# Weights and states of a hybrid decoder step laid out block by block by the host, on eight cores

## The chip, the cores and the metric

The kernel runs on the 8 cores of one Trainium2 chip. Each core works alone on its share of the batch (one prompt sequence of 2048 tokens and 16 of the 128 sample sequences of 8 tokens), with all weights. Time is device microseconds of the slowest core, from one launch. The rearrangement of arrays on the host, before and behind the launch, is outside the metric. Differences of under about 1% can't be told from no change here.

## The reference, cut to what matters

Two sub-layers. The mixer works with parallel head groups: an HGRN2 gated linear recurrence (state of 128x128 for each of 4 heads) and a chunked gMLP-style spatial gate. Behind it stands a SwiGLU feed-forward layer (FFN). Both are wrapped by RMSNorm and by shift, scale and gate from a conditioning vector:

```
mod = silu(c) @ w_ada + b_ada                      # six sections of 1024 columns
h   = rmsnorm(x) * (1 + sc1) + sh1
zq, zf, zi, zu, zv, zg = columns of h @ w_in       # 3072 columns in all
oa, s_new = hgrn2(zq, zf, zi, zg, s0);  ob, v_rows = chunk_mlp(zu, zv)
x   = x + g1 * rmsnorm(concat(oa, ob) @ w_out)
h2  = rmsnorm(x) * (1 + sc2) + sh2
x   = x + g2 * rmsnorm((silu(h2 @ w_gate) * (h2 @ w_up)) @ w_down)
```

D_MODEL is 1024, the FFN has 2816 columns. Prompts start from a zero state. Samples start from `state_hgrn`, and the updated states of both go out. All arrays are float32 in memory; weights are rounded to bfloat16 on the way into SBUF.

## The kernel before

Each engine has a program written by hand, and the semaphores in `Events` order them. TensorE follows the list `PE_ORDER` (lines 105 to 170).

**Setup.** `w_ada` sections 1 and 0 come as four transfers of 512 columns (`load_ada`, L1386, into the tiles wO, wO, qk and hT). Then `w_in` comes: the F and Q columns as two pairs of heads each (`load_pair` in GpSimd's program, L1535), then I, V, U and G as 512 columns each (`load_cols`, L1538). GpSimd (POOL) issues all of these, since they convert float32 to bfloat16. SyncE (SP) loads the prompt's tokens, 128 rows to a tile, in groups of four tiles (`load_group`, L1648), the matrix of the spatial gate (`wspat`, L1710) and two broadcast rows of `vecs` (L1714). TensorE transposes group "0" ("trc", L655), multiplies the sections with the conditioning vector ("ada", `project`, L465), then makes f and q for four heads of group 1 (`by_head`, L496), then zi, zv, zu and zg for four token tiles (`by_token`, L465), with the transposes of token group "1" between zu and zg. Tile group "1" is loaded by SP behind the first zi; it has to be squared (ScalarE, ACT), given a root (POOL) and scaled (VectorE, DVE, L1034) before TensorE transposes it.

**Rounds 8 to 24.** In each round one token tile goes through the recurrence and the spatial gate. SP transposes the keys (`ktok`, L1688) and the mixed output (`oabT`, L1695) by DMA. TensorE takes `ktok` for the state step (L533) and `oabT` for the product with `w_out` (L465). The rest of `w_ada` comes as 16 quarters of 256 columns (`load_quarter`, L1391), issued up to round 13, and `w_out` as one transfer (L1559) between the quarters of the setup.

**Rounds 21 to 24** carry the 16 sample sequences as well. SP loads the state of sequence j (`load_s0`, L1675) into one of four slots; ACT casts it (L855), TensorE multiplies (L560, L566), DVE updates the slot in place, and SP stores it (`store_s0`, L1679). Sequence j+3 is loaded only when the store of j-1 has landed. Between them TensorE runs the first units of the FFN.

**FFN.** `w_gate` and `w_up` come as 22 blocks of 128 columns each, once for each of two halves of the tokens, 88 transfers over a ring of 8 slots (`blocks_upto`, L1530). A slot is filled again when TensorE is through with it. `w_down` comes as 22 transfers of 128 full rows (L1606). Behind the last gate/up unit of a half TensorE runs `down` (L633).

**Layout before.** Every weight lies in memory as the reference has it, with rows of 1024 to 6144 columns. A transfer of n columns takes, for each of 128 partitions, 8 pieces of n float32 from rows 128 apart. So a block is 1024 pieces of 512 bytes, a quarter or a pair 1024 of 1 KB, a `w_ada` chunk or a `load_cols` 1024 of 2 KB, and `w_out` 1024 of 4 KB (as read; they are written at half of that). `w_down` is 128 pieces of 4 KB a transfer. A state is 512 pieces of 512 bytes, read and written alike.

Of the kernel before, what the change touches and what calls it, by code (L numbers as in the profile page):

```python
# [28 lines left out]
WCOL = [512, 0, 1024, 2560, 1536, 2048]  # L29
# [147 lines left out]
def build_nc():  # L177
# [12 lines left out]
    wada_v = w_ada.rearrange("(kc p) n -> p kc n", p=128)  # L190
    win_v = w_in.rearrange("(kc p) n -> p kc n", p=128)
    wout_v = w_out.rearrange("(kc p) n -> p kc n", p=128)
    wg_v = w_gate.rearrange("(kc p) n -> p kc n", p=128)
    wu_v = w_up.rearrange("(kc p) n -> p kc n", p=128)
# [5 lines left out]
    with ExitStack() as es:  # L200
# [79 lines left out]
        wI_f = wI[:].rearrange("p a k n -> p (a k n)")  # L280
        actS = [t[:].bitcast(BF16) for t in (kb, gv, tg)]
# [163 lines left out]
        def pe_program(e):  # L445
# [926 lines left out]
        def pool_program(e):  # L1372
# [145 lines left out]
            def blocks_upto(n):  # L1518

                while blk_next[0] < min(n, len(BLOCKS)):  # L1520
# [9 lines left out]
                    e.dma_start(out=ring[k % NRING].rearrange("p (k n) -> p k n", k=8), in_=(wg_v if w == "gate" else wu_v)[:, :, j * 128:(j + 1) * 128]).then_inc(*l_blk[k % NRING].at((sg_, j, w)))  # L1530
# [19 lines left out]
            for i in (1, 2, 3, 4):  # L1550
# [91 lines left out]
        def sp_program(e):  # L1642
# [26 lines left out]
            def load_s0(j):  # L1669
# [40 lines left out]
            e.dma_start(out=wsraw.rearrange("p (h s) -> p h s", h=4), in_=wspat.rearrange("h t s -> t h s")).then_inc(*l_ws.at(0))  # L1710
# [57 lines left out]
            e.dma_start(out=o_sp.rearrange("h k v -> k h v"), in_=Sst[:].rearrange("p (h v) -> p h v", h=4)).then_inc(*s_sp.at(0))  # L1768
# [95 lines left out]
```

## Time and profile before

| what | us |
|---|---|
| median of 3 runs, slowest core | 947.29 |
| lowest and highest run | 941.27, 950.42 |
| span of the profiled execution, slowest core (core 0) | 944.7 |
| span of the quickest core (core 1) in it | 929.7 |

The page gives the span of the profiled execution, from the first to the last instruction. Its whole time is not shown apart; the median of the runs is 2.6 us above this span. PE is busy for 842.6 us (89%), DVE for 418.6, POOL for 401.9 and ACT for 297.4. Of the packets of the 16 DMA engines 124,848 are of POOL's queue (`software_dynamic`, 49.82 MB, 48.1% of the engines' span) and 73,106 of SP's (`hardware_dynamic`, 72.89 MB, 29.0%). MB are counted as written: the bfloat16 side of a converting transfer. A share can pass 100% where packets of an engine overlap.

### The profile page before, as it was taken

To read this page: it belongs to the slowest core of one execution; us is meant where nothing else is said; L and a number is where in the kernel's file an instruction comes from. 1 tells how busy PE (TensorE), PEld (TensorE's weight loads), DVE (VectorE), ACT (ScalarE), POOL (GpSimd) and SP (SyncE) were. 2 spreads that over 40 slices of the span, in tenths; PEclk is the share of its full clock that TensorE was granted. 3 is DMA by queue.
4 is the path that set the end of the run, shared out by engine and by line. 5 is a ranking of instruction groups with operands and counts; after the bars stand their busy time and mean duration, and the time that the engine had idled before them with its cause. 6 is when DMAs were issued, how large, how long until landed. Compare 5 with 4: busy or idle time off the path is not lost.

```text
span 944.7 us, 15187 instructions; the slowest of 8 cores (929.7 to 944.7 us)
## 1 busy us (share of the span) xinstructions
PE 842.6 (89%) x4750; PEld 421.9 (45%) x4836; DVE 418.6 (44%) x630; ACT 297.4 (31%) x614; POOL 401.9 (43%) x456
## 2 busy tenths in 40 slices
PE   0479879999899896778889999999999999999995
PEld 0334434554454464334344444444455555554442
DVE  1176356876989976777441422133322222211111
ACT  3145543446457455323222311112111111110110
POOL 4213545766768779535233552143422222202233
PEclk9988877888999999899999999999999999999998
DMA  9999994699544349979999499946587777701332
GB/s 177 153 152 200 131 207 62 124 172 170 117 106 169 85 79 194 201 185 208 195 191 154 66 146 157 140 122 182 182 110 68 67 68 68 67 1 45 113 111 89
DMA packets 198031, 123.69 MB, mean 131 GB/s; under 512 B 134449, under 2 KB 180657, under 8 KB 197954
## 3 DMA queue, kind: packets, MB, share of 16 engines
q0 software_dynamic: 124848, 49.82, 48.1%
q1 hardware_dynamic: 73106, 72.89, 29.0%
q8 instruction: 42, 0.69, 0.3%
q14 instruction: 35, 0.29, 0.1%
HBM read 139.86 MB, written 22.81 MB: 172 GB/s over the span
## 4 chain that ended last, share of the span: by engine, by line
PE 69%; DMA 12%; DVE 7%; issue 6%; POOL 2%; SPq 2%; ACT 2%; POOLq 0%; DVEq 0%; ACTq 0%
PE pp L465 45%; PE pp L633 17%; DMA wI<-w_in 4%; PE pp L496 3%; DMA o_ss<-gv 2%; DMA xa<-xp 2%; DVE xa L1034 1%; DMA oabT<-oab 1%; PE pp L655 1%; DMA o_ss<-Gbc 1%; PE pp L589 1%; DMA gv<-s 1%; DVE Pi L1104 1%; DVE Sst L1150 1%; DVE Pb L1082 1%
## 5 line engine op out<-in xcount | busy, mean ns | idle before, releaser
L465 PE MATMUL pp<-hT,qk 128*128 128x512 bf16 x855 | 200.1, 386 | 7.0 <-DVE wI L1244 3.3
L465 PE MATMUL pp<-wI,hT 128*128 128x512 bf16 x506 | 131.9, 420 | 6.7 <-DMA wI<-w_in 4.6
L465 PEld LDWEIGHTS pp<-hT,qk 128*128 128x128 bf16 x880 | 85.7, 99 | 106.6 <-issue 13.2
L728 ACT ACTIVATE junk<-pp 128x128 bf16<-128x128 f32 (+1 forms) x102 | 53.5, 524 | 203.9 <-PE pp L633 132.5
L1508 POOL TENSOR_TENSOR xr<-mt,xr 128x1024 f32<-128x1024 f32 x34 | 82.6, 2430 | 40.4 <-DVE mt L1212 33.9
L1212 DVE SCALAR_TENSOR_TENSOR mt<-pp,rm,Gbc 128x1024 f32<-128x1024 f32 x34 | 42.5, 1251 | 124.2 <-POOL rm L1405 124.1
L465 PEld LDWEIGHTS pp<-wI,hT 128*128 128x128 bf16 x512 | 53.9, 106 | 79.8 <-issue 54.4
L1244 DVE TENSOR_TENSOR wI<-Pi,pp 128x512 bf16<-128x512 f32 x45 | 30.9, 687 | 127.0 <-ACT Pi L884 127.0
L1244 DVE TENSOR_TENSOR wI<-Pb,pp 128x512 bf16<-128x512 f32 x43 | 29.6, 688 | 122.0 <-ACT Pb L884 122.0
L1530 POOL DMA_DIRECT2D qk<-w_gate x33 | 30.2, 914 | 123.4 <-PE pp L465 123.4
L465 PE MATMUL pp<-wO,oabT 128*128 128x512 bf16 x266 | 68.0, 413 | 8.7 <-DMA oabT<-oab 8.0
L884 ACT ACTIVATE Pi<-pp 128x512 f32<-128x512 f32 (+1 forms) x55 | 29.6, 538 | 128.0 <-PE pp L465 128.0
L1403 POOL TENSOR_SCALAR rm<-ssm 128x1 f32<-128x1 f32 x34 | 8.1, 237 | 141.8 <-ACT junk L728 141.0
L633 PE MATMUL pp<-vx,wI 128*128 128x512 bf16 x282 | 67.1, 379 | 0.3
L496 PE MATMUL pp<-hT,wI 128*128 128x512 bf16 x237 | 64.1, 422 | 2.2 <-issue 0.4
L884 ACT ACTIVATE Pb<-pp 128x512 f32<-128x512 f32 (+1 forms) x55 | 29.0, 526 | 116.6 <-PE pp L465 116.6
L633 PE MATMUL pp<-wO,wI 128*128 128x512 bf16 x251 | 59.9, 379 | 0.3
L1104 DVE RECIPROCAL Pi<-Pb 128x512 f32<-128x512 f32 x17 | 56.9, 3345 | 0.0
L655 PE MATMUL pp<-ident,xa 128*128 128x128 f32 x160 | 26.0, 321 | 26.5 <-DVE xa L1034 20.2
L465 PEld LDWEIGHTS pp<-wO,oabT 128*128 128x128 bf16 x272 | 27.9, 105 | 43.1 <-issue 24.8
L633 PEld LDWEIGHTS pp<-vx,wI 128*128 128x128 bf16 x288 | 28.2, 98 | 34.0
L465 PE MATMUL pp<-hT,vst 128*128 128x512 bf16 x172 | 41.4, 379 | 0.2
(256 smaller groups left out, 1282.3 us busy)
## 6 DMA issues: line engine op xcount, KB each, us to landing
x1d<-xr SPq DMA_DIRECT2D x17, 512.0 KB, 4.2
xr<-x1d SPq DMA_DIRECT2D x17, 512.0 KB, 3.4
qk<-w_gate POOLq DMA_DIRECT2D x33, 256.0 KB, 7.1
xa<-xp SPq DMA_DIRECT2D x16, 512.0 KB, 10.7
xr<-xp SPq DMA_DIRECT2D x16, 512.0 KB, 6.8
xa<-x1d SPq DMA_DIRECT2D x16, 512.0 KB, 5.5
yp<-xr SPq DMA_DIRECT2D x16, 512.0 KB, 2.6
qk<-w_up POOLq DMA_DIRECT2D x22, 256.0 KB, 8.4
```

Of the source, the lines that this page charges most:

```text
L465: i_ = e.matmul(out, lhsT=lhs(kc), rhs=rhs(kc), start=(kc == 0), stop=(kc == 7))
L496: i_ = e.matmul(out, lhsT=wI[:, kind, kc, h * 128:(h + 1) * 128], rhs=hT[:, buf_of(g), kc, :], start=(kc == 0), stop=(kc == 7))
L589: i_ = e.matmul(pp[3][:, half * 512:(half + 1) * 512], lhsT=(selP if n % 2 == 0 else selS)[:], rhs=grow[n][0:17, half * 512:(half + 1) * 5 ...
L633: i_ = e.matmul(pr[:, half * 512:(half + 1) * 512], lhsT=act_at(j, part, c0, 128), rhs=wd_at[j][:, half * 512:(half + 1) * 512], start=(j ...
L655: i_ = e.transpose(out=out[:, t * 128:(t + 1) * 128], in_=xa[:, t, c * 128:(c + 1) * 128], identity=ident[:])
L728: e.activation(out=junk[:, 0:n], in_=src, func=AF.Square, scale=scale, accum_out=acc).then_inc(*out_ev[0].at(out_ev[1]))
L884: e.activation(out=tf[n % 2][:, 0:w], in_=bank(fills["gu", u][0][0])[:, 0:w], func=AF.Silu).then_inc(*e_si.at(u))
L1104: e.reciprocal(out=Pi[:], in_=Pb[:]).then_inc(*e_Pi.at((g, h)))
L1212: e.scalar_tensor_tensor(out=mt[:], in0=pr[:, :], scalar=rm[:, 0:1], in1=Gbc[:, smp, :], op0=ALU.mult, op1=ALU.mult).then_inc(*e_mt.at((ki ...
L1244: e.tensor_tensor(out=act_at(u[1], u[2], 0, n), in0=tf[k % 2][:, 0:n], in1=bank(fills["gu", u][0][1])[:, 0:n], op=ALU.mult).then_inc(*e_ac ...
L1508: e.tensor_tensor(out=xr[:, b, :], in0=mt[:], in1=xr[:, b, :], op=ALU.add).then_inc(*(e_x1 if kind == "m" else e_y).at(i))
L1530: e.dma_start(out=ring[k % NRING].rearrange("p (k n) -> p k n", k=8), in_=(wg_v if w == "gate" else wu_v)[:, :, j * 128:(j + 1) * 128]).th ...
```

## The change

The host rearranges the arrays so that what one transfer brings to a partition lies in one run: `w_ada` as 24 quarters [128, 2048], `w_in` as six kinds [128, 4096] (F and Q by pairs of heads), `w_out` [128, 8192], `w_gate` and `w_up` as 22 blocks [128, 1024], `wspat` [128, 512], and the states [16, 128, 512], in and out. The number of transfers, their order, their queues, their waits and their bytes stay as they are. TensorE's reads follow the new place of a column within the tiles: `ada` and `by_head` index differently, with as many matmuls of the same shapes.

```
-    w_ada = din("w_ada", [D, 6 * D]); w_in = din("w_in", [D, 3072]); w_out = din("w_out", [D, D])
-    w_gate = din("w_gate", [D, DFF]); w_up = din("w_up", [D, DFF]); w_down = din("w_down", [DFF, D])
+    w_ada = din("w_ada", [24, 128, 2048]); w_in = din("w_in", [6, 128, 4096]); w_out = din("w_out", [128, 8 * D])
+    w_gate = din("w_gate", [NJ, 128, D]); w_up = din("w_up", [NJ, 128, D]); w_down = din("w_down", [DFF, D])
...
+        wI_k = lambda kind: wI_f[:, kind * 4096:(kind + 1) * 4096]
+        head_w = lambda kind, h, kc: wI_k(kind)[:, (h // 2) * 2048 + kc * 256 + (h % 2) * 128:(h // 2) * 2048 + kc * 256 + (h % 2) * 128 + 128]
...
-                    i_ = e.matmul(out, lhsT=wI[:, kind, kc, h * 128:(h + 1) * 128], rhs=hT[:, buf_of(g), kc, :], start=(kc == 0), stop=(kc == 7))
+                    i_ = e.matmul(out, lhsT=head_w(kind, h, kc), rhs=hT[:, buf_of(g), kc, :], start=(kc == 0), stop=(kc == 7))
...
-                e.dma_start(out=ada_at[ch].rearrange("p (k n) -> p k n", k=8), in_=wada_v[:, :, ch * 512:(ch + 1) * 512]).then_inc(*l_ada[ch // 2].at(ch % 2))
+                e.dma_start(out=ada_at[ch].rearrange("p (q n) -> p q n", q=2), in_=w_ada[2 * ch:2 * ch + 2].rearrange("q p n -> p q n")).then_inc(*l_ada[ch // 2].at(ch % 2))
...
-                e.dma_start(out=adq_at[n].rearrange("p (k n) -> p k n", k=8), in_=wada_v[:, :, c0:c0 + 256]).then_inc(*l_adq[n % 5].at((sec, k)))
+                e.dma_start(out=adq_at[n], in_=w_ada[sec * 4 + k]).then_inc(*l_adq[n % 5].at((sec, k)))
...
-                    e.dma_start(out=ring[k % NRING].rearrange("p (k n) -> p k n", k=8), in_=(wg_v if w == "gate" else wu_v)[:, :, j * 128:(j + 1) * 128]).then_inc(*l_blk[k % NRING].at((sg_, j, w)))
+                    e.dma_start(out=ring[k % NRING], in_=(w_gate if w == "gate" else w_up)[j]).then_inc(*l_blk[k % NRING].at((sg_, j, w)))
...
-                e.dma_start(out=wI[:, kind, :, p * 256:(p + 1) * 256], in_=win_v[:, :, WCOL[kind] + p * 256:WCOL[kind] + (p + 1) * 256]).then_inc(*l_win[kind, p].at(0))
+                e.dma_start(out=wI_k(kind)[:, p * 2048:(p + 1) * 2048], in_=w_in[kind, :, p * 2048:(p + 1) * 2048]).then_inc(*l_win[kind, p].at(0))
...
-                e.dma_start(out=wI[:, k], in_=win_v[:, :, WCOL[k]:WCOL[k] + 512]).then_inc(*l_win[k].at(0))
+                e.dma_start(out=wI_k(k), in_=w_in[k]).then_inc(*l_win[k].at(0))
...
-                    e.dma_start(out=wO[:].rearrange("p (k n) -> p k n", k=8), in_=wout_v).then_inc(*l_wo.at(0))
+                    e.dma_start(out=wO[:].rearrange("p (k n) -> p k n", k=4), in_=w_out.rearrange("p (k n) -> p k n", k=4)).then_inc(*l_wo.at(0))
...
-                e.dma_start(out=s0slot[j % 4].rearrange("p (h v) -> p h v", h=4), in_=s0[j].rearrange("h k v -> k h v")).then_inc(*l_s0[j % 4].at(j // 4))
+                e.dma_start(out=s0slot[j % 4], in_=s0[j]).then_inc(*l_s0[j % 4].at(j // 4))
...
-                e.dma_start(out=o_ss[j].rearrange("h k v -> k h v"), in_=s0slot[j % 4].rearrange("p (h v) -> p h v", h=4)).then_inc(*s_ss[j % 4].at(j // 4))
+                e.dma_start(out=o_ss[j], in_=s0slot[j % 4]).then_inc(*s_ss[j % 4].at(j // 4))
```

The loads of `wspat` (L1710) and the store of the prompt's state (L1768) change in the same way; `w_down` stays.

## Rows read from the trace of the kernel before

**Rows 1.** Page, part 2: packets of all DMA queues, by size.
```profile
DMA packets 198031, 123.69 MB, mean 131 GB/s; under 512 B 134449, under 2 KB 180657, under 8 KB 197954
```

**Rows 2.** Waits, whole span, PE: us in total, times, longest us.
```profile
PE pp L560 <- ACT hSb L855: 8.1, 5, 2.0
PE pp L465 <- DMA oabT<-oab: 8.0, 1, 8.0
...
PE pp L533 <- DMA ktok<-kf: 5.3, 1, 5.3
...
PE pp L465 <- DMA wI<-w_in: 4.6, 1, 4.6
...
PE pp L465 <- DMA hT<-w_ada: 4.2, 1, 4.2
```

**Rows 3.** Busy time by stretch: us, then PE, PEld, DVE, ACT, POOL; PEclk, DMA share, GB/s.
```profile
400.00:480.00 80.00, 65.92 (x401) 32.23 (x408) 47.78 (x79) 21.77 (x49) 31.66 (x35) 0.95 1.16 207
...
560.00:680.00 120.00, 119.42 (x547) 54.41 (x556) 32.01 (x32) 23.57 (x41) 41.86 (x45) 1.00 0.86 158
```

**Rows 4.** Busy time of PE in two stretches: us, PE busy, PEclk, DMA, GB/s.
```profile
67.70:72.90 5.20, 5.12 (x13) 0.50 1.14 167
...
379.00:384.00 5.00, 4.86 (x13) 0.55 1.81 161
```

**Rows 5.** Timeline, 6 to 123 us: start us, us, engine, line, op.
```profile
6.17 0.91 POOL L1386 DMA_DIRECT2D hT<-w_ada  x1
...
27.33 0.89 POOL L1535 DMA_DIRECT2D wI<-w_in  x1 [15.58 <-issue]
...
49.04 10.31 PE L496 MATMUL pp<-hT,wI 128*128 128x512 bf16 x47 [0.21 <-ACT hT L767]
...
67.78 2.72 PE L465 MATMUL pp<-wI,hT 128*128 128x512 bf16 x6 [4.57 <-DMA wI<-w_in]
...
96.02 4.50 PE L655 MATMUL pp<-ident,xa 128*128 128x128 f32 x32
...
107.69 1.43 SPq L1688 DMA_TRANSPOSE ktok<-kf  x1
...
122.09 0.58 PE L533 MATMUL pp<-vx,ktok 128*128 128x128 bf16 x4 [5.35 <-DMA ktok<-kf]
```

**Rows 6.** DMA issues, whole span: count, KB each as written, median us to landing.
```profile
wO<-w_out POOLq DMA_DIRECT2D x1, 2048.0 KB, 23.4
...
o_ss<-Gbc SPq DMA_DIRECT2D x8, 256.0 KB, 8.2
...
hT<-w_ada POOLq DMA_DIRECT2D x1, 1024.0 KB, 35.6
...
oabT<-oab SPq DMA_TRANSPOSE x17, 4.8
```

**Rows 7.** Queue rows of 690:740, 229:262, 14:34, 860:930, 113:121 (two), 430:475 (two): packets, MB, share.
```profile
q0 software_dynamic: 14560, 3.67, 79.4%
...
q0 software_dynamic: 3120, 1.57, 38.5%
...
q0 software_dynamic: 3306, 3.34, 115.5%
...
q1 hardware_dynamic: 2016, 7.34, 28.7%
...
q0 software_dynamic: 545, 1.12, 94.3%
q1 hardware_dynamic: 537, 0.18, 15.7%
...
q0 software_dynamic: 11719, 2.95, 74.2%
q1 hardware_dynamic: 9760, 6.24, 62.7%
```

**Rows 8.** Page, part 5: the issue of gate blocks by POOL.
```profile
L1530 POOL DMA_DIRECT2D qk<-w_gate x33 | 30.2, 914 | 123.4 <-PE pp L465 123.4
```

More of the change, by code:

```diff
@@ L180, in build_nc @@
     dout = lambda n, s: nc.dram_tensor(n, s, F32, kind="ExternalOutput").ap()
-    xp = din("xp", [SEQ, D]); xs = din("xs", [128, D]); s0 = din("s0", [NSAMP, 4, 128, 128])
-    call = din("call", [17, D]); vecs = din("vecs", [128, 128]); wspat = din("wspat", [4, 128, 128])
-    w_ada = din("w_ada", [D, 6 * D]); w_in = din("w_in", [D, 3072]); w_out = din("w_out", [D, D])
-    w_gate = din("w_gate", [D, DFF]); w_up = din("w_up", [D, DFF]); w_down = din("w_down", [DFF, D])
-    yp = dout("yp", [SEQ, D]); ys = dout("ys", [128, D]); o_sp = dout("o_sp", [4, 128, 128])
-    o_ss = dout("o_ss", [NSAMP, 4, 128, 128]); o_vp = dout("o_vp", [128, 512]); o_vs = dout("o_vs", [128, 512])
+    xp = din("xp", [SEQ, D]); xs = din("xs", [128, D]); s0 = din("s0", [NSAMP, 128, 512])
+    call = din("call", [17, D]); vecs = din("vecs", [128, 128]); wspat = din("wspat", [128, 512])
+    w_ada = din("w_ada", [24, 128, 2048]); w_in = din("w_in", [6, 128, 4096]); w_out = din("w_out", [128, 8 * D])
+    w_gate = din("w_gate", [NJ, 128, D]); w_up = din("w_up", [NJ, 128, D]); w_down = din("w_down", [DFF, D])
+    yp = dout("yp", [SEQ, D]); ys = dout("ys", [128, D]); o_sp = dout("o_sp", [128, 512])
+    o_ss = dout("o_ss", [NSAMP, 128, 512]); o_vp = dout("o_vp", [128, 512]); o_vs = dout("o_vs", [128, 512])
     x1d = nc.dram_tensor("x1d", [17, 128, D], F32).ap()
@@ L189, in build_nc @@
     yp_t = yp.rearrange("(n p) d -> n p d", p=128)
[L190 to L194, printed above, removed]
     x_of = lambda i: xs if i == 0 else xp_t[i - 1]
@@ L490, in by_head @@
                     for hh in range(4):
-                        i_ = project(out[:, hh * 128:(hh + 1) * 128], lambda kc: wI[:, kind, kc, hh * 128:(hh + 1) * 128], lambda kc: hS[:, kc, :])
+                        i_ = project(out[:, hh * 128:(hh + 1) * 128], lambda kc: head_w(kind, hh, kc), lambda kc: hS[:, kc, :])
                     return i_
@@ L1709, in sp_program @@
             e.wait_ge(*e_ada.by(0))
-            e.dma_start(out=wsraw.rearrange("p (h s) -> p h s", h=4), in_=wspat.rearrange("h t s -> t h s")).then_inc(*l_ws.at(0))
+            e.dma_start(out=wsraw, in_=wspat).then_inc(*l_ws.at(0))
             for k, (dst, row) in enumerate(((lng, R_LNG), (lnb, R_LNB))):
@@ L1767, in sp_program @@
             e.wait_ge(*e_st.by(16))
-            e.dma_start(out=o_sp.rearrange("h k v -> k h v"), in_=Sst[:].rearrange("p (h v) -> p h v", h=4)).then_inc(*s_sp.at(0))
+            e.dma_start(out=o_sp, in_=Sst[:]).then_inc(*s_sp.at(0))
             mixed_transposed(0)
@@ L1838 @@
     vec[R_BS:R_BS + 4] = f(b_spatial)[0]
-    shared = {"vecs": vec, "wspat": f(w_spatial)[0], "w_ada": f(w_ada)[0], "w_in": f(w_in)[0], "w_out": f(w_out)[0],
-              "w_gate": f(w_gate)[0], "w_up": f(w_up)[0], "w_down": f(w_down)[0]}
+    cols = lambda w, n: f(w.reshape(8, 128, w.shape[1] // n, n).transpose(2, 1, 0, 3).reshape(w.shape[1] // n, 128, 8 * n))
+    pairs = cols(f(w_in)[0][:, 0:1024], 256).reshape(2, 2, 128, 2048).transpose(0, 2, 1, 3).reshape(2, 128, 4096)
+    wide = cols(f(w_in)[0][:, 1024:3072], 512)
+    win = f(np.stack([pairs[1], pairs[0], wide[0], wide[3], wide[1], wide[2]]))
+    shared = {"vecs": vec, "wspat": f(f(w_spatial)[0].transpose(1, 0, 2).reshape(128, 512)), "w_ada": cols(f(w_ada)[0], 256), "w_in": win,
+              "w_out": cols(f(w_out)[0], D)[0], "w_gate": cols(f(w_gate)[0], 128), "w_up": cols(f(w_up)[0], 128), "w_down": f(w_down)[0]}
+    heads_last = lambda a: np.ascontiguousarray(a.reshape(-1, 128, 4, 128).transpose(0, 2, 1, 3))
     in_maps = []
@@ L1845 @@
         m["xs"] = x_sample[c * NSAMP:(c + 1) * NSAMP].reshape(128, D)
-        m["s0"] = state_hgrn[0, c * NSAMP:(c + 1) * NSAMP]
+        m["s0"] = f(state_hgrn[0, c * NSAMP:(c + 1) * NSAMP].transpose(0, 2, 1, 3).reshape(NSAMP, 128, 512))
         m["call"] = np.concatenate([c_prompt[c:c + 1], c_sample[c * NSAMP:(c + 1) * NSAMP]], axis=0)
@@ L1857 @@
     y_s = np.concatenate([R[c]["ys"].reshape(NSAMP, 8, D) for c in range(NCORES)], 0)
-    s_p = np.stack([R[c]["o_sp"] for c in range(NCORES)], 0)[None]
-    s_s = np.concatenate([R[c]["o_ss"] for c in range(NCORES)], 0)[None]
+    s_p = heads_last(np.stack([R[c]["o_sp"] for c in range(NCORES)], 0))[None]
+    s_s = heads_last(np.concatenate([R[c]["o_ss"] for c in range(NCORES)], 0))[None]
     v_p = np.stack([R[c]["o_vp"].reshape(128, 4, 128) for c in range(NCORES)], 0)[None]
```

6 lines of the change are left out of this document (2 added, 4 removed).

## The prediction

> **What bounds the kernel now.** I read the stretches first, then PE's waits, then the timeline of the setup, then the DMA queues. From about 480 us on the kernel is PE's alone: between 560 and 680 us PE is busy for 119.42 of 120 us [rows 3], though the DMA engines are busy for 0.86 of it, and the waits list no DMA there. So about half of the span can gain nothing from transfers, and whatever is gained ahead of it comes out at the end one for one. Ahead of it PE waits at a few places that end with a transfer: 4.2 us for the last chunk of `w_ada`, 4.6 us for the I columns of `w_in`, 5.3 us for the first `ktok`, 8.0 us for one `oabT`, and 8.1 us for the cast of sample states, which waits for their loads [rows 2]. That is 30.2 us. After two of these waits PE runs for some 5 us at about half clock (0.50 and 0.55, near 1.2 of 2.4 GHz) before it is back at its rate [rows 4]; at full clock this work would take about 2.6 and 2.7 us, so each wait drags some 2.2 to 2.6 us behind it.
>
> **The price of a packet.** The count in [rows 7] times 16 engines times the stretch gives the mean time of one packet. Blocks (512 bytes read): 0.794 x 16 x 50 us / 14560 = 43.6 ns. Quarters (1 KB): 0.385 x 16 x 33 / 3120 = 65 ns. `w_ada` chunks (2 KB): 1.155 x 16 x 20 / 3306 = 112 ns. `w_out` (4 KB) beside a transpose: 0.943 x 16 x 8 / 545 = 221 ns. SP's 4 KB packets without conversion, at the quiet end: 0.287 x 16 x 70 / 2016 = 159 ns. By the KB read that is 87, 65, 56, 55 and 40 ns. The trace before has no packet of 8 KB or more but 77 of the instruction queues (198,031 less 197,954) [rows 1], so the new ones of 8 and 16 KB are not shown. I bound them by the two nearest: 40 ns a KB (a plain 4 KB packet) and 55 ns (the converting one), which is 320 to 440 ns for 8 KB. In engine time:
> - a block: 64 packets an engine x 43.6 = 2.8 us, after 8 x 160 to 221 ns = 1.3 to 1.8 us;
> - a quarter or a pair: 64 x 65 = 4.2 us, after 8 x 320 to 440 = 2.6 to 3.5 us;
> - a `w_ada` chunk or a `load_cols`: 64 x 112 = 7.2 us, after 5.1 to 7.0 us;
> - `w_out`: 64 x 221 = 14.1 us, after 10.2 to 14.1 us.
>
> **The rate in the setup.** Packets overlap (share 115.5%), so engine time alone does not set it. Between 14 and 34 us, 3.34 MB are written as bfloat16, so 6.68 MB are read in 20 us: 334 GB/s [rows 7]. I take that rate for the whole setup after the change. The lower end is what the kernel gets now over the way to the last chunk: four chunks of 2.10 MB and a token group of 2.10 MB, 10.5 MB, landed at 6.17 + 35.6 = 41.8 us [rows 5, 6], from about 5 us on, is 285 GB/s. The upper end is what SP's 159 ns packets would give: 16 x 4096 bytes / 159 ns = 412 GB/s. The Trainium skill ("DMA: Bandwidth & Descriptors", section "Specifications") puts a core's share of HBM at about 358 GB/s, whatever the packets; the 334 lie under it, and by 358 the sums below for 334 would move another 2 to 5 us forward.
>
> One stall goes besides. POOL stands still from 11.75 to 27.33 us ahead of the fourth pair [rows 5], without a releaser, with seven transfers of 1024 pieces handed over; the wait looks like room for pieces in the queue. With 128 or 256 pieces a transfer all of setup's transfers are handed over by about 18 us, so that the queue no longer runs thin.
>
> **Setup, step by step.**
> 1. Last `w_ada` chunk: 5 + 10.5 MB / 334 GB/s = 36.4 us in place of 41.8. What follows it (products, modulation of token group 0, f at 49.04) moves with it: -5.4 us (0 to -11.4 at 285 and 412 GB/s).
> 2. I columns: by them 17.6 MB have come (add four pairs, I, `wspat` and two broadcasts): 57.7 us. PE was through with q 4.57 us before 67.78, at 63.2 [rows 5]; now at 57.8. So the wait of 4.6 goes, and with it the half clock (2.6): -7.2 us (0 to -7.2). PE is now 12.6 us early at zi, zv and zu; V and U come at 64 and 70 us at this rate, in time.
> 3. What is late next: token group 1. SP loads it behind the first zi, beside V, U and G. With all of them 26.0 MB have come, at 82.8 us; squares, root and scaling take some 6 us more, 89 us. PE would be at its transposes at 96.02 - 12.6 = 83.4. So these start at 89 in place of 96.0, and of the 12.6 us 7 are left. That is a give-back of 5.6 us (0 to 7).
> 4. `ktok`: issued at 107.69 - 7 = 100.7, just behind `w_out`, which is issued 3 us ahead of it. `w_out` has 4.2 MB, 12.6 us at 334 GB/s, and is done at about 111; `ktok` lands by 112.5 at the latest instead of at 122. PE arrives at 116.7 - 7 = 109.7. The wait of 5.3 shrinks to about 3: -2.5 us (+2 to -5.3).
>
> Setup: -5.4 - 7.2 + 5.6 - 2.5 = -9.5 us.
>
> **Rounds 19 to 24.** `oabT` near 368 us took 10.9 us to land where the median is 4.8 [rows 6]; five blocks and two states were under way. Those blocks are 5 x 2.8 = 14 us of engine time now, 6.5 to 9 after, and they were issued 6 to 10 us ahead of it. At the median landing PE would wait 2 us; with the half clock behind it that is -6 - 2.2, of which I take -6 (0 to -10). Then the states: between 430 and 475 us the two queues claim 0.742 + 0.627 = 137% of the engines [rows 7]. POOL's 11,719 packets, some 11.4 blocks, shrink from 33 to 15 to 20 us of 45, and a state from 32 packets an engine of 512 bytes to 8 of 2 KB. Demand falls under 100%, so a store should land in 4 to 5 us in place of 8.2 [rows 6]. A slot goes through a store, a load and the update in turn, so the sequences come faster; PE, busy for 65.9 of 80 us [rows 3], then meets fewer waits. I take half of the 8.1 us: -4 (0 to -8.1).
>
> **What costs or brings nothing.** Blocks from 480 us on land earlier; PE never waits for them, and POOL itself waits 123 us for PE to free slots [rows 8]. Were that cover gone, 1 us a block would be the most. Shorter issues on POOL lie in that same idle time. Quarters in rounds 9 to 13: no wait of PE on this core names them. PE's new indices change neither the count nor the shape of a matmul: 0.
>
> **Sum.** -9.5 - 6 - 4 = -19.5 us against the span of 944.7, so 925.2. The runs' median stands 2.6 us above the span: 928.
>
> **The rivals.**
> - *Bytes, not packets, set the time* (chance 0.25). For: from 2 to 4 KB packets the read rate did not rise, 334 against (2 x 1.12 + 0.18 MB) / 8 us = 302 GB/s [rows 7]. Against: 512-byte reads give 2 x 3.67 MB / 50 us / 0.794 = 185 GB/s. Then the setup's steps 1 and 2 give 2 us, and the late stage, where pieces are small, 5: 940 us. The Trainium skill's fit for a transfer issued by GpSimd ("DMA: Bandwidth & Descriptors", section "Anatomy of one DMA — SWDGE (gpsimd) path"), a fixed 2.0 us and bytes over 436 GB/s, knows no pieces either; by it nothing would change at all; the 185 GB/s disagree with it.
> - *Every DMA wait goes* (0.13): 30.2 us and 4.8 of half clock, 35 us: 912. For: each has a DMA at its end. Against: step 3, and the sequences' chain through ACT and DVE.
> - *Runs are cut into packets of 4 KB* (0.06), so that the change does less than it says. Blocks and states are as forecast; chunks keep 302 to 334 GB/s. Setup gives 5 rather than 9.5 us: 932.
> - *Large packets crowd out SP's queue, and the kernel is slower* (0.06). Between 113 and 121 us the queues sent 545 and 537 packets [rows 7]: one for one. A transpose has 32 (`ktok`) or 64 (`oabT`) packets an engine. Beside two quarters an `oabT` lets 64 x 65 ns = 4.2 us of POOL's packets pass today, and a `ktok` 2.1. After, all 16 packets of 320 to 440 ns fit in between, 5 to 7 us. That is 2 and 4 us more, in each of six rounds with quarters, up to 36 us. If half of it reaches PE, +18 us, and the setup's gain is all that stands against it: 944.7 + 18 - 9.5 + 2.6 = 956. Against: PE shows no such wait in these rounds now, and quarters and transposes are issued some us apart. It decides from where transposes between 200 and 300 us land later than some 8 us.
>
> **How the numbers follow.** The forecast has 0.50; its own range, from setup -4 to -14 and late -3 to -15, is 918 to 940. With the first two rivals the range is 913 to 945; the slower case and a tail under 913 are left out. A measurement here tells about 1% (9.5 us) from no change. Faster by over 1% (under 937.8): nearly all of the forecast (0.48), the second rival (0.13), a fifth of the first (0.05) and most of the third (0.05), 0.71. Slower by over 1%: 0.06. Within: 0.23.
>
> **What would show it.** In the profile after: POOL's queue with about a seventh of its 124,848 packets; no stall of POOL before 28 us; f at 42 to 45 us; no wait for `wI<-w_in`, but one of 3 to 6 us at the transposes of group 1 near 83 to 89 us (step 3); `ktok` landing in 9 to 12 us; in 400 to 480 us a DMA share well under 1.16, stores landing in 4 to 5 us and fewer waits at L560; PE's stretches from the last gate/up units on as long as before. It is wrong if f still starts at 48 us or later, or if transposes between 150 and 400 us make PE wait.

## The result, and the profile after

The changed kernel takes 938.99 us (median of 21 runs, beside 945.27 us for the kernel before on the same chips). The ratio is 0.9933, with a 95% interval from 0.9914 to 0.9952: 6.3 us faster, 4.5 to 8.1. Three of these runs, and four of the 21 of the kernel before, fell in a slower state of the chip (1023 us and more); the ratio leaves them out. The forecast was 20 us. The time lies in the range, but two thirds of the gain did not come. The profiled execution has a span of 937.5 us on its slowest core, core 3, from which the rows below are taken if nothing else is said.

The page after, its parts 2, 3 and 5 (packets by size, queues, costliest groups of instructions), answers to [rows 1, 7, 8]:

```profile
DMA packets 80655, 123.69 MB, mean 132 GB/s; under 512 B 44337, under 2 KB 44465, under 8 KB 79938
...
q0 software_dynamic: 20528, 49.82, 33.7%
q1 hardware_dynamic: 60050, 72.89, 27.1%
...
L1525 POOL DMA_DIRECT2D qk<-w_gate x33 | 18.6, 564 | 136.2 <-PE pp L461 136.2
...
L1100 DVE RECIPROCAL Pi<-Pb 128x512 f32<-128x512 f32 x17 | 56.8, 3344 | 4.8 <-DMA o_vp<-Pi 4.8
```

The layout does what it says. POOL's queue (q0) has 20,528 packets instead of 124,848, while the bytes of all queues are the same 123.69 MB, and one issue takes POOL 564 ns instead of 914. The packets cost what the prediction said: as written, those of 2 KB (blocks) took 173 ns in the median, those of 4 KB (quarters) 324, those of 8 KB (the I, V, U and G columns) 710, which is 5.7 us an engine for such a load, forecast at 5.1 to 7.0. That the time moved so little is therefore not because the packets stayed short. (The last line, a wait of VectorE, is read further down.)

PE's waits over the whole span (us in total, times, longest us), for [rows 2]:

```profile
PE pp L651 <- DVE xa L1030: 24.9, 10, 15.8
PE pp L529 <- DMA ktok<-kf: 11.7, 2, 10.8
...
PE pp L461 <- DMA oabT<-oab: 6.4, 2, 6.1
...
PE pp L461 <- DMA hT<-w_ada: 5.0, 1, 5.0
...
PE pp L556 <- ACT hSb L851: 3.6, 3, 2.3
```

The wait for the I columns of `w_in` (4.6 us) has gone from the head of the list, and the sequence's waits for the cast states fell from 8.1 to 3.6 us. But the wait for the first `ktok` doubled, from 5.3 to 10.8 us, and the one long wait for `oabT` is another one: not 8.0 us near 371 us, but 6.1 us at 222 us. The stretches and the landing times (for [rows 3, 6]):

```profile
90.00:100.00 10.00, 4.92 (x20) 4.16 (x21) 4.07 (x7) 6.40 (x11) 2.95 (x5) 0.55 0.18 35
...
120.00:130.00 10.00, 2.23 (x12) 1.44 (x13) 1.39 (x5) 0.89 (x5) 0.00 (x0) 0.58 1.01 215
400.00:480.00 80.00, 71.05 (x428) 34.21 (x426) 49.46 (x83) 23.07 (x51) 26.04 (x34) 0.96 0.98 231
560.00:680.00 120.00, 120.00 (x558) 54.41 (x557) 32.93 (x33) 23.58 (x41) 37.01 (x40) 1.00 0.62 153
```
```profile
wO<-w_out POOLq DMA_DIRECT2D x1, 2048.0 KB, 18.1
...
o_ss<-Gbc SPq DMA_DIRECT2D x8, 256.0 KB, 5.0
...
hT<-w_ada POOLq DMA_DIRECT2D x1, 1024.0 KB, 33.8
...
lng<-vecs SPq DMA_DIRECT2D x1, 256.0 KB, 17.6
```

In 400 to 480 us PE is busy for 71 us where it was 66, and a state's store lands in 5.0 us instead of 8.2. From 560 us on PE is full, as before. So the late stage improved. The setup is where to look: between 90 and 100 us the DMA engines are busy for only 0.18 (0.10 to 0.41 over the eight cores, where the kernel before had 1.02 to 1.15), and in both stretches in which PE stands still its clock falls towards half (0.55, 0.58). The timeline (for [rows 5]; start us, us, engine, line, op):

```profile
46.39 14.05 PE L492 MATMUL pp<-hT,wI 128*128 128x512 bf16 x64
60.85 7.12 PE L461 MATMUL pp<-wI,hT 128*128 128x512 bf16 x32 [0.41 <-DMA wI<-w_in]
62.81 2.19 SPq L1643 DMA_DIRECT2D xa<-xp  x4
...
90.68 1.06 ACT L724 ACTIVATE junk<-xa 128x1024 bf16<-128x1024 f32 x1 [2.90 <-DMA xa<-xp]
92.00 0.23 POOL L1398 TENSOR_SCALAR rp<-ssp 128x4 f32<-128x4 f32 x1 [8.57 <-ACT junk L724]
94.43 0.45 PE L651 MATMUL pp<-ident,xa 128*128 128x128 f32 x1 [5.95 <-DVE xa L1030]
...
105.47 0.64 POOL L1554 DMA_DIRECT2D wO<-w_out  x1
108.28 1.56 SPq L1683 DMA_TRANSPOSE ktok<-kf  x1
...
127.77 0.59 PE L529 MATMUL pp<-vx,ktok 128*128 128x128 bf16 x4 [10.80 <-DMA ktok<-kf]
```

f starts at 46.39 us and zi at 60.85, 3 and 9 us earlier than on this core before. SP issues the second token group 10.7 us earlier on this core (62.81 against 73.52), and yet its last tile reaches ScalarE 2.3 us later (90.68 against 88.40). From there on the setup is no earlier than before.

Medians over the eight cores (us) show where gains come and go. "Last tile" is the start of ScalarE's last square of a token group; "2nd group" is the time from SP's issue to that. The first chunk step is the first state step, which waits for `ktok`. Such tables here read one profiled execution of each kernel, while the ratios come from all of its runs.

| kernel | f | zi | 2nd group | first chunk step | third group's last tile | first product of w_out | down starts |
|---|---|---|---|---|---|---|---|
| before | 48.8 | 68.1 | 15.1 | 120.6 | 134.2 | 147.4 | 596.0 |
| after | 45.6 | 60.0 | 27.0 | 125.6 | 135.2 | 147.1 | 585.8 |

Eight microseconds won at zi are 0.3 us at the first product of `w_out`.

### The profile page after: what moved, and what is told of

Its sections match the earlier page's. It is cut to its first block, busy times and chain, and to the rows that moved or that the text cites. A ratio compares the mean times of both kernels' runs of the same rounds, so it can differ in the third digit from the quotient of the medians.

```text
span 937.5 us, 15273 instructions; the slowest of 8 cores (918.8 to 937.5 us)
## 1 busy us (share of the span) xinstructions
PE 827.1 (88%) x4836; PEld 417.8 (45%) x4836; DVE 421.0 (45%) x630; ACT 298.3 (32%) x614; POOL 363.9 (39%) x456
## 2 busy tenths in 40 slices
DMA packets 80655, 123.69 MB, mean 132 GB/s; under 512 B 44337, under 2 KB 44465, under 8 KB 79938
## 3 DMA queue, kind: packets, MB, share of 16 engines
q0 software_dynamic: 20528, 49.82, 33.7%
q1 hardware_dynamic: 60050, 72.89, 27.1%
## 4 chain that ended last, share of the span: by engine, by line
PE 60%; DMA 18%; DVE 10%; issue 5%; POOL 3%; ACT 2%; SPq 1%; POOLq 0%; DVEq 0%; ACTq 0%
PE pp L461 38%; PE pp L629 17%; DMA xa<-xp 5%; DMA wI<-w_in 4%; DMA ktok<-kf 3%; PE pp L492 2%; DVE Pi L1100 2%; DMA x1d<-xr 2%; DVE xa L1030 1%; DMA Gbc<-s 1%; DMA o_vp<-Pi 1%; DMA o_ss<-Gbc 1%; DVE Pb L1078 1%; DVE Sst L1146 1%; DMA tg<-s 1%
## 5 line engine op out<-in xcount | busy, mean ns | idle before, releaser
L461 PEld LDWEIGHTS pp<-hT,qk 128*128 128x128 bf16 x880 | 85.8, 99 | 104.1 <-issue 10.9
L461 PE MATMUL pp<-wI,hT 128*128 128x512 bf16 x512 | 117.1, 383 | 4.7 <-DVE qk L1117 3.3
L461 PEld LDWEIGHTS pp<-wI,hT 128*128 128x128 bf16 x512 | 50.2, 99 | 66.9 <-issue 10.0
L461 PE MATMUL pp<-wO,oabT 128*128 128x512 bf16 x272 | 65.6, 397 | 8.2 <-DMA oabT<-oab 6.4
L1525 POOL DMA_DIRECT2D qk<-w_gate x33 | 18.6, 564 | 136.2 <-PE pp L461 136.2
L629 PE MATMUL pp<-wO,wI 128*128 128x512 bf16 x256 | 60.5, 379 | 0.0
L651 PE MATMUL pp<-ident,xa 128*128 128x128 f32 x160 | 28.1, 331 | 32.5 <-DVE xa L1030 24.9
L724 ACT ACTIVATE junk<-xa 128x1024 bf16<-128x1024 f32 x32 | 33.7, 1054 | 27.6 <-DMA xa<-xp 25.3
```

What stands on the lines that cost most here:

```text
L461: i_ = e.matmul(out, lhsT=lhs(kc), rhs=rhs(kc), start=(kc == 0), stop=(kc == 7))
L629: i_ = e.matmul(pr[:, half * 512:(half + 1) * 512], lhsT=act_at(j, part, c0, 128), rhs=wd_at[j][:, half * 512:(half + 1) * 512], start=(j ...
L651: i_ = e.transpose(out=out[:, t * 128:(t + 1) * 128], in_=xa[:, t, c * 128:(c + 1) * 128], identity=ident[:])
L724: e.activation(out=junk[:, 0:n], in_=src, func=AF.Square, scale=scale, accum_out=acc).then_inc(*out_ev[0].at(out_ev[1]))
L1525: e.dma_start(out=ring[k % NRING], in_=(w_gate if w == "gate" else w_up)[j]).then_inc(*l_blk[k % NRING].at((sg_, j, w)))
```

## The experiments

**Which half of the change brings the time.** Two kernels take the change apart at the end of the setup. In `late_only` the diff of `w_ada`, `w_in`, `w_out` and `wspat` is undone; in `setup_only` that of `w_gate`, `w_up` and the states.

```diff
 # late_only
-    w_ada = din("w_ada", [24, 128, 2048]); w_in = din("w_in", [6, 128, 4096]); w_out = din("w_out", [128, 8 * D])
+    w_ada = din("w_ada", [D, 6 * D]); w_in = din("w_in", [D, 3072]); w_out = din("w_out", [D, D])
...
 # setup_only
-    w_gate = din("w_gate", [NJ, 128, D]); w_up = din("w_up", [NJ, 128, D])
+    w_gate = din("w_gate", [D, DFF]); w_up = din("w_up", [D, DFF])
...
```

In the two texts that follow, theory 1 is that the setup's gain is eaten before the first chunk step.

Expected of `late_only`: 

> Blocks of w_gate and w_up and the sample states laid out as after, all of the setup (w_ada, w_in, w_out, wspat) as before. Theory 1 (the setup's gain of about 8 us at zi is eaten before the first chunk step, and the rest of the change brings all of the time): first chunk step back at 120 to 121 us (after: 125.6, before: 120.6, medians over the cores), its wait for ktok back near 4 to 5 us, time 935 to 938 us, as fast as the full change or 1 to 4 us faster. Rival (the setup brings the gain, the late loads bring nothing): 944 to 946 us, as before.

Expected of `setup_only`: 

> w_ada, w_in, w_out and wspat laid out as after, the blocks and the sample states as before. Theory 1: zi starts at 60 us as after (before: 68), first chunk step at 124 to 127 us, and the time is 944 to 949 us, no gain or a small loss. Rival (the setup brings the gain): 936 to 940 us.

Measured: `late_only` 0.9937 of before (0.9919 to 0.9955), 6.0 us faster; `setup_only` 1.0015 (0.9989 to 1.0040), no gain. In `late_only` the first chunk step starts at 118.0 us, even earlier than expected. In `setup_only` zi starts at 60.5 us, the first chunk step at 125.6 and the first product of `w_out` at 147.2. Theory 1 holds for the time: the whole measured gain is that of blocks and states, and the setup's part is worth nothing, although each of its transfers is cheaper. That goes for the slowest core, which is the metric. Over all eight cores, in the mean of the runs that make up the ratio, `setup_only` takes 932.9 us where the kernel before takes 936.2, and its quickest core 921.0 instead of 927.9. Where the slowest core loses this again is told below, at the wait at 222 us.

**Blocks or states.** The same again, one of the two alone.

Expected of `blocks_only`: 

> Only w_gate and w_up laid out block by block; the setup's weights and the sample states as before. The prediction gave the blocks 6 us by way of oabT in rounds 19 to 24 and nothing from 480 us on: 938 to 940 us, the wait for oabT near 371 us gone. Rival (the states bring the late gain, by the sequence's waits): 944 to 946 us.

Expected of `states_only`: 

> Only the sample states laid out head by head in one run a partition; all weights as before. The prediction gave the states 4 us: 940 to 942 us, with fewer waits of the sequence's products near 390 to 470 us. Rival (the states are hidden behind the blocks): 944 to 946 us.

Measured: `blocks_only` 0.9987 (0.9959 to 1.0015), `states_only` 0.9929 (0.9903 to 0.9956), 6.7 us faster. The forecast had it the other way round, 6 us for the blocks and 4 for the states. PE's waits on core 3 show why: the kernel before in 345 to 400 us (two lines) and in 400 to 480 us (one), then `blocks_only` in 345 to 400 us, then `states_only` in 400 to 480 us.

```profile
PE pp L465 <- DMA oabT<-oab: 6.6, 1, 6.6
...
PE pp L597 <- DVE mt L1212: 1.2, 1, 1.2
...
PE pp L560 <- ACT hSb L855: 7.6, 4, 4.0
```
```profile
PE pp L565 <- DVE p2b L1222: 3.4, 1, 3.4
PE pp L596 <- DVE mt L1211: 2.9, 1, 2.9
PE pp L559 <- ACT hSb L854: 1.4, 2, 0.7
PE pp L464 <- DMA oabT<-oab: 0.7, 1, 0.7
```
```profile
PE pp L526 <- DVE wI L1245: 5.0, 2, 4.4
PE pp L561 <- ACT hSb L856: 1.8, 1, 1.8
```

The blocks do take the wait for `oabT` away: 0.7 us, where this core had 6.6 before. But two waits for VectorE, 3.4 and 2.9 us, stand in its place; before, these two came to 1.2 us together. In all, PE's waits in this stretch fall from 11.8 to 8.4 us. One thing that holds VectorE up is again a transfer: SP's store `o_vp` lands in 6.5 us instead of 4.8, and VectorE waits 2.1 us for it instead of 0.7. In the full change this store takes 9.3 us on core 3, VectorE waits 4.8 us for it (the last line of the page above), and PE, behind it, 5.7 us for `mt`. The states alone shorten the sequence's own waits from 7.6 to 1.8 us on this core, and little comes back in the same stretch.

**What eats the setup's gain.** From here on theory 1 is that a DMA engine takes one packet of SP's queue for one of POOL's, so that long packets of POOL's starve SP's queue. Theory 2 is that only bytes count. Three kernels change nothing but the length of a packet of the setup's weights; the bytes, the issues and their order stay.

```diff
 # wout_4k: w_out in eight pieces of 4 KB read
-    w_out = din("w_out", [128, 8 * D])
+    w_out = din("w_out", [8, 128, 1024])
-    e.dma_start(out=wO[:].rearrange("p (k n) -> p k n", k=4), in_=w_out.rearrange("p (k n) -> p k n", k=4)).then_inc(*l_wo.at(0))
+    e.dma_start(out=wO[:].rearrange("p (k n) -> p k n", k=8), in_=w_out.rearrange("k p n -> p k n")).then_inc(*l_wo.at(0))
 # win_4k: w_in in four pieces a kind
-    e.dma_start(out=wI_k(k), in_=w_in[k]).then_inc(*l_win[k].at(0))
+    e.dma_start(out=wI_k(k).rearrange("p (a n) -> p a n", a=4), in_=w_in[k].rearrange("a p n -> p a n")).then_inc(*l_win[k].at(0))
...
 # pieces_4k: both, and w_ada in two pieces a block
```

Expected of `wout_4k`: 

> The full change, but w_out laid out in eight pieces, so that its load is 1024 packets of 4 KB read, where after has 128 of 32 KB; same bytes, same issue. Theory 1 (an engine gives SP's queue one packet for one of POOL's, so long packets of POOL's starve SP's): ktok, issued behind w_out, lands sooner; the wait at the first chunk step falls from 10.8 to 5 to 6 us, the first chunk step starts at 119 to 121 us, time 934 to 937 us. Theory 2 (the bytes ahead of ktok set its landing, whatever their packets): wait 10 to 11 us, first chunk step at 125 us, time 939 us.

Expected of `win_4k`: 

> The full change, but w_in alone in pieces of 4 KB read a packet (after: 8 and 16 KB); w_ada in 8 KB and w_out in 32 KB as after. The second token group's four tiles took, from SP's issue to ScalarE's start on the last, 15.0 us before, 27.0 after and 19.8 with all pieces of 4 KB (medians over the cores). Theory 1 (the packets of the queue beside set it): 19 to 22 us here too, last tile by 87 us, while the first chunk step still waits 8 us or more for ktok behind w_out's long packets; time 936 to 939 us. Rival (it was w_ada's packets, or the later issue, that shortened it): 25 us or more.

Expected of `pieces_4k`: 

> The full change, but w_ada, w_in and w_out laid out in pieces of 4 KB read a packet (w_ada after: 8 KB, w_in: 8 and 16 KB, w_out: 32 KB); blocks and states as after. Theory 1 (crowding of SP's queue by long packets): xa of the second token group lands at least 5 us earlier than at 90 us, the first chunk step starts by 120 us, no wait of 5 us or more for oabT beside the quarters of w_ada near 220 us, o_vp lands in 4 to 6 us, time 925 to 932 us. Theory 2 (bytes alone): milestones and time as after, within 2 us, 937 to 941 us.

| kernel | POOL's packets beside the second group, KB read | 2nd group | wait for ktok | first chunk step | first product of w_out | ratio to before |
|---|---|---|---|---|---|---|
| before | 2 | 15.1 | 5.1 | 120.6 | 147.4 | |
| after | 16 | 27.0 | 10.4 | 125.6 | 147.1 | 0.9933 |
| wout_4k | 16 | 27.4 | 5.1 | 121.7 | 149.8 | 0.9965 (0.9940 to 0.9989) |
| win_4k | 4 | 18.8 | 10.4 | 120.8 | 142.2 | 0.9909 (0.9869 to 0.9948) |
| pieces_4k | 4 | 19.8 | 5.0 | 117.6 | 146.2 | 0.9917 (0.9891 to 0.9942) |

The landing follows the packets, place by place. Where `w_in` is cut, the second group takes 19 us instead of 27; where `w_out` is cut, the wait for `ktok` halves; where neither is, neither moves. Bytes alone would have left all of them alike, so theory 2 falls for these two places. The queue rows show the rule itself: core 3, first after in 73 to 78 us, then `pieces_4k` in the same stretch, then the kernel before in 78 to 84 us (packets, MB written, share of 16 engines):

```profile
q0 software_dynamic: 83, 0.64, 74.6%
q1 hardware_dynamic: 89, 0.33, 24.3%
```
```profile
q0 software_dynamic: 229, 0.45, 56.9%
q1 hardware_dynamic: 231, 0.82, 48.2%
```
```profile
q1 hardware_dynamic: 350, 1.30, 63.0%
q0 software_dynamic: 361, 0.37, 43.6%
```

83 packets beside 89, 229 beside 231: one for one, whatever they weigh (361 beside 350 in the kernel before, at 2 KB read). At 16 KB read a packet of POOL's, SP gets 0.33 MB through in these 5 us; at 4 KB, 0.82 MB. SP's broadcasts `lng` and `lnb`, which stand ahead of the second group, take 17.6 and 14.1 us after, where they took 13.3 and 9.2 on this core before; that this has the same reason is likely, but was not tried alone.

Two expectations of the time were missed. `pieces_4k` was to take 925 to 932 us and took 935; its second group's last tile came 3.6 us earlier in the median and not 5. And `wout_4k` refutes half of its expectation (934 to 937 us; it took 941). The wait for `ktok` fell by 5 us as theory 1 said, and the time got no better: 0.9965, with a first product of `w_out` at 149.8 us. The wait was long, but something else was as late as its end. The slowest two cores of that execution then lost 11.7 and 13.4 us more in the wait at 222 us, which is told below.

**What ends the setup.** In the table of medians that is the third token group, which SP issues right behind `ktok` and `xr`. In all kernels so far its last square starts at 130 to 137 us, and the first product of `w_out` follows some 12 to 13.5 us later, whatever `ktok` did. Theory 3: POOL's order of program holds back the issues of the quarters and of `w_out` behind the value chains of chunks 2 and 3, to 100 and 105 us. After, the loads before them are done early, so the engines stand nearly idle from 90 to 100 us (0.18 on core 3), and then `w_out`, quarters, `ktok`, `xr` and the third group land together, 5.49 MB as written between 98 and 131 us. The experiment moves these issues up to the norm of group 1:

```diff
                 if i == 2:
                     norm_rstd("1")
+                    load_quarter(2)
+                    load_quarter(3)
+                    e.dma_start(out=wO[:].rearrange("p (k n) -> p k n", k=4), in_=w_out.rearrange("p (k n) -> p k n", k=4)).then_inc(*l_wo.at(0))
                 value_rstd(i)
                 value_gain(i)
-                if i < 3:
-                    load_quarter(2 * i - 2)
-                    load_quarter(2 * i - 1)
-                elif i == 3:
-                    e.dma_start(out=wO[:].rearrange("p (k n) -> p k n", k=4), in_=w_out.rearrange("p (k n) -> p k n", k=4)).then_inc(*l_wo.at(0))
-                else:
+                if i == 1:
+                    load_quarter(0)
+                    load_quarter(1)
+                elif i == 4:
                     load_quarter(4)
```

Expected of `wo_early`, the move on the full change: 

> The full change, with one thing moved: POOL issues the quarters of w_ada into xS and Gbc and the load of w_out right behind the norm of token group 1 (near 94 us), not behind the value chains of chunks 2 and 3 (100 and 105 us). Theory 3 (what eats the setup's gain is the byte total of the loads that POOL's program order holds back: the DMA engines stand nearly idle from 90 to 100 us, and then w_out, the quarters, ktok, xr and the third token group land together until 131 us): the DMA share from 90 to 100 us rises from 0.15 to over 0.5, the wait for ktok at the first chunk step falls from 10.8 to 4 to 7 us, the third group's last tile lands 4 to 7 us sooner, the first product of w_out starts at 141 to 144 us (after: 147.1) and the time falls by 3 to 6 us against after, to 933 to 936 us. Rival (the packets' length alone crowds SP's queue, wherever w_out stands): ktok's wait stays at 9 us or more or moves into the third group's tiles, first product of w_out at 146 to 148 us, time 938 to 940 us.

Expected of `before_wo_early`, the move on the kernel before: 

> The kernel before, no part of the change, with only the move of wo_early. Theory 3 says the gain of that move lies in a stretch in which the DMA engines stand idle, and before they don't (share 1.1 from 90 to 110 us): first product of w_out at 146 to 149 us, time within 3 us of before (942 to 948 us). Rival (the move is good by itself): 937 to 941 us.

Expected of `pieces_4k_wo_early`: 

> The same move, with w_ada, w_in and w_out in pieces of 4 KB read a packet as in pieces_4k. Theory 3 with theory 1: both gains stand, first product of w_out at 139 to 142 us, time 928 to 932 us, faster than the kernel before and than the full change. Rival (the two take the same microseconds): 934 to 936 us as pieces_4k.

Expected of `pieces_2k_wo_early`: 

> As pieces_4k_wo_early with pieces of 2 KB read a packet. If shorter packets beside SP's queue go on helping: the second group's tiles take 16 to 18 us, but f and zi start later (f 47 to 49, zi 64 to 67 us) by the price of more packets; time 928 to 933 us. If the packets' own price decides: 934 us or more. That the optimum lies near 4 KB is my guess: 930 to 934 us.

Expected of `win_wout_4k_wo_early`: 

> As pieces_4k_wo_early, but w_ada stays in packets of 8 KB as after. If w_ada's packets do no harm (they are few once SP's loads matter): zi 61 to 62 us, first product of w_out at 139 to 141 us, 927 to 930 us. If the quarters of w_ada hold back oabT near 220 us: waits of 5 us or more there on some cores, 930 to 934 us.

| kernel | 2nd group | first chunk step | third group's last tile | first product of w_out | ratio to before | median us (before) |
|---|---|---|---|---|---|---|
| before_wo_early | 15.1 | 119.5 | 135.2 | 147.8 | 0.9995 (0.9972 to 1.0018) | 946.25 (945.88) |
| wo_early | 27.2 | 121.2 | 131.5 | 143.1 | 0.9917 (0.9887 to 0.9947) | 936.2 (946.64) |
| win_wout_4k_wo_early | 18.5 | 115.7 | 126.1 | 138.6 | 0.9845 (0.9808 to 0.9882) | 932.9 (945.88) |
| pieces_4k_wo_early | 19.8 | 115.3 | 128.1 | 140.6 | 0.9836 (0.9812 to 0.9859) | 929.3 (946.64) |
| pieces_2k_wo_early | 16.3 | 115.2 | 130.9 | 142.3 | 0.9833 (0.9799 to 0.9866) | 931.59 (945.88) |

Theory 3 holds at its place. The move alone, on the kernel before, brings nothing; there was no idle stretch to fill (1.02 to 1.15). On the full change the share from 90 to 100 us rises from 0.16 to 0.70 in the median over the cores (0.33 to 1.05), and the first product of `w_out` comes 4 us forward; in time the difference to after (0.9917 against 0.9933) is within the intervals. With short packets as well it is clear: `pieces_4k_wo_early` is 15.5 us faster than before (13.3 to 17.8), against 7.8 for `pieces_4k` without the move. Its rows, from core 5, its slowest (windows, then timeline):

```profile
90.00:100.00 10.00, 8.53 (x40) 7.12 (x41) 4.91 (x10) 6.38 (x9) 4.72 (x8) 0.66 1.10 167
...
120.00:130.00 10.00, 9.56 (x78) 4.76 (x76) 5.69 (x13) 6.18 (x12) 5.19 (x7) 0.91 0.96 201
```
```profile
66.52 2.63 SPq L1644 DMA_DIRECT2D xa<-xp  x4
...
86.42 1.06 ACT L724 ACTIVATE junk<-xa 128x1024 bf16<-128x1024 f32 x1 [2.63 <-DMA xa<-xp]
...
116.15 0.59 PE L529 MATMUL pp<-vx,ktok 128*128 128x128 bf16 x4 [3.73 <-DMA ktok<-kf]
...
140.81 3.61 PE L461 MATMUL pp<-wO,oabT 128*128 128x512 bf16 x16 [0.57 <-ACT Gbc L869]
```

The stretch from 90 to 100 us is filled (1.10 instead of 0.18), and in 120 to 130 us PE works for 9.56 us instead of 2.23. My guess that the best length lies near 4 KB is not borne out: 2 KB gives the same time, with the second group sooner (16.3 us) and zi later (66.3 us against 62.7); the two intervals reach 2 to 3 us to either side.

**The wait at 222 us.** The kernel after has waits of 5.6 to 9.5 us for `oabT` between 212 and 227 us on four cores, and two more of some 4 us; before, the longest there was 4.1 us. The transpose itself lands in time. SP issues it late, because in SP's program it stands behind a wait for the store of an x1 tile (L1738). That store is issued right behind a token group of four tiles, and both share the engines with two quarters. Core 3 of the kernel after (the quarters, the token group, the store, then the transpose):

```profile
201.56 0.65 POOL L1386 DMA_DIRECT2D xS<-w_ada  x1
202.21 0.55 POOL L1386 DMA_DIRECT2D Gbc<-w_ada  x1
...
198.02 2.69 SPq L1643 DMA_DIRECT2D xa<-xp  x4
201.72 0.33 SPq L1699 DMA_DIRECT2D x1d<-xr  x1
...
217.67 1.27 SPq L1690 DMA_TRANSPOSE oabT<-oab  x1
```

SP's waits on core 3 between 195 and 235 us, after and then `pieces_4k`:

```profile
SPq L1738 <- DMA x1d<-xr: 25.7, 2, 14.6
```
```profile
SPq L1738 <- DMA x1d<-xr: 12.3, 2, 9.6
```

The longest of these waits between 190 and 240 us, as a median over the cores, goes with the packets of `w_ada`: 7.7 us before and 7.9 in `late_only` (1 KB read), 9.1 to 9.8 in the three kernels with pieces of 2 or 4 KB, 10.2 to 14.1 in after and the five others with 8 KB. The longest are those of `win_wout_4k_wo_early`, where six cores wait 5.3 to 12.7 us for `oabT`: its setup ends first of all (138.6 us), and its time is no better than that of `pieces_4k_wo_early`.

Time is that of the slowest core, and in these kernels the cores that end last are those with this wait. The spans of the profiled executions:

| kernel | cores that wait 4.5 us or more for `oabT` near 220 us | their waits, us | their spans, us | spans of the other cores, us |
|---|---|---|---|---|
| before | 0 | | | 929.7 to 944.7 |
| setup_only | 5 | 4.8 to 8.7 | 934.5 to 943.1 | 920.6 to 927.0 |
| after | 4 | 5.6 to 9.5 | 934.2 to 937.5 | 918.8 to 927.3 |
| wout_4k | 5 | 5.3 to 13.4 | 931.4 to 945.3 | 921.3 to 929.9 |
| win_4k | 5 | 4.7 to 9.6 | 921.1 to 930.4 | 913.7 to 914.0 |
| win_wout_4k_wo_early | 6 | 5.3 to 12.7 | 917.2 to 933.9 | 913.5 to 915.1 |

`setup_only` shows what the wait is worth, as the late gain has no part in it. From the first product of `w_out` to the fifth its three cores without the wait take 67.8 to 68.8 us, the kernel before takes 72.8 to 76.2, and the five cores with the wait take 71.6 to 76.0; at the fourth product the two kinds are still within 5 us of each other (193.9 to 198.4 us). So the setup's layout does save some 5 us in these rounds, and the wait takes most or all of them back, with PE's clock at half for 3 to 10 us at it. Behind the fifth product the five cores take 714.6 to 722.8 us to the end and the three 709.0 to 711.9. That the wait is what costs the slowest core its gain is read from these times; no kernel takes the wait alone away. In `wo_early` the two groups do not part so (917.1 to 933.0 with the wait, 913.7 to 928.3 without). In `pieces_4k`, where only one core waits over 4.5 us, the three slowest cores (933.2 to 937.0 us) are those in which the store `o_vp` took 7.9 to 10.0 us; in the others it took 6.0 to 6.5.

## Why the prediction was wrong, step by step

- *Setup step 1* (last chunk of `w_ada`, -5.4): right in kind, too large. Its landing shortened from 36.6 to 33.8 us on core 3 and f came 3.2 us earlier in the median. POOL's stall went, but the I, V, U and G columns were handed over at 27.1 to 30.1 us and not by 18, as POOL's norm of group 0 stands ahead of them.
- *Setup step 2* (I columns, -7.2): held in kind. The wait is 0.4 us, the half clock behind it is gone (1.00 from 60.85 to 66 us, where [rows 4] had 0.50 behind the wait), and zi starts 8.1 us earlier in all, not 12.6.
- *Setup step 3* (second token group next, landed at 82.8, scaled at 89): the step that failed. The place was right, the price was not. I let SP's loads share the rate by bytes; the engines share it by packets. From SP's issue to ScalarE's last square the group took 27.0 us in the median, where it took 15.1 before. It landed near 89 us and its transposes began at 92.7 us in the median, 2.7 us before the old time and not 7.
- *Setup step 4* (`ktok` lands by 112.5 "at the latest", wait 3): failed for the same reason, and its bound was none. Behind the long packets of `w_out` the wait became 10.4 us. On the path it cost little, though: `wout_4k` takes it back, and its first product of `w_out` comes no earlier (149.8 against 147.1 us). What I had not asked is what is late behind `ktok`: the third token group, which ends the setup in every kernel measured. So the setup's sum of -9.5 us was 0 on the slowest core (`setup_only`: -1.0 to +3.8), and -3.3 in the mean of the cores.
- *Rounds 19 to 24*: the wait for `oabT` near 371 us went as forecast, but the 6 us for it were mis-sized: the blocks alone bring 1.2 us, not told from nothing, since VectorE's `p2b` and `mt` are late next. The states' 4 us were 6.7. Together -6.0 (`late_only`) in place of -10.
- *What costs or brings nothing*: from 480 us on it held. The quarters of rounds 9 to 13 were put at nothing, as no wait of PE named them before. After the change they do cost: the wait at 222 us stands beside them, and the cores that have it are the slowest. This was also a sign that the prediction had named against itself (transposes between 150 and 400 us that make PE wait).
- *The rivals.* "Bytes, not packets" forecast 940, next to the result, with nearly the split that was measured (2 us from the setup and 5 late, against 0 and 6.0), for a reason that `win_4k`, `wout_4k` and the queue rows refute. That was luck. "Large packets crowd out SP's queue" had the mechanism, one packet for one, with 0.06; it put it at the transposes in the rounds with quarters, where PE waits once, 5.6 to 9.5 us on half of the cores, those that end last, and there not because the transpose lands late but because SP issues it late; and it did not have the setup's token groups. It forecast slower, and the kernel is not slower. Runs cut to 4 KB were a rival that I took for a smaller gain (932). The runs were not cut: the trace has packets of up to 16 KB as written. Cut in the layout, and with the early issue, they are faster than the change.

The Trainium skill ("DMA: Bandwidth & Descriptors", section "Queues, rings and completion order") says that a DMA engine takes turns between the queues that have work, a whole packet at a time. The trace agrees: 83 beside 89 and 229 beside 231 packets in 5 us. The same page ("SWDGE vs HWDGE vs iDMA") has a packet of a GpSimd transfer at 4096 bytes or less by preference, as the boundary at which an engine changes over. The trace has larger ones, up to 16 KB as written, so here it is no bound. As a preference the runs bear it out: with the early issue the ratio is 0.9836 with pieces of 4 KB read, against 0.9917 with the long ones; without it the two are not told apart (0.9917 and 0.9933). SP's group lands sooner still at 2 KB (16.3 us).

That `win_4k`, with a first product of `w_out` at 142.2 us, has no better ratio than `pieces_4k` with 146.2 is in part the choice of execution: the profiled one of `win_4k` took 932.0 us, near the quickest of its runs, that of `pieces_4k` 938.5, its longest. For the rest, the mean of the cores over the runs that make up the ratio fell by 13.7 us in `win_4k` (938.7 to 925.0) and by 10.9 in `pieces_4k` (936.2 to 925.3), as their first products would have it; the slowest cores of `win_4k` are those with the wait at 222 us. What stays open is how much time a kernel would gain in which SP issues the transpose ahead of that wait for the store; it was not tried.

## What to carry to other kernels

A longer run makes a transfer cheaper and its neighbour dearer: where two queues share the engines packet by packet, give the queue that nobody waits for the shorter packets. When loads get faster, look for the issues that the program holds back: the time won first turns into idle engines, and the next loads then pile up. Ask of each wait that is to go what is late right behind it; here it was VectorE twice, and a token group once. And where the slowest core is the time, look at all cores: a gain on most of them can be lost on the ones that count.

## What the runs showed of the hardware

- The queues of SP and POOL were served packet for packet, at 2, 4 and 16 KB read a packet of POOL's alike, so that a queue's share of the bytes followed from the lengths: 0.33 MB of SP's in 5 us beside 16 KB, 0.82 MB beside 4 KB.
- Pieces that lie one behind the other were put together: the load of `w_out` names four runs of 8 KB a partition, but while it and three quarters were under way, from 98 to 131 us, POOL's queue had 576 packets for 3.67 MB. The quarters are 128 runs each, so `w_out` has at most 192 packets for its 2 MB; the packets of 16 KB as written in the trace are 128, 1.63 us each in the median. A layout in which the pieces lie apart keeps them apart: in `pieces_4k` 229 packets carried 0.45 MB, 2 KB each as written.
